# Turning the probabilities on VectorE, with small changes at both ends of a hybrid attention block

**Profiler page.** The page is one execution under the profiler, slowest core; times in us unless marked ns, Lnnn a source line. Parts: engine busy times, 40 slices in busy tenths (PEclk is TensorE's granted clock), DMA queues, the critical chain, the costliest instruction groups (busy, mean ns, idle before and its releaser), DMA issues.

```text
span 195.7 us, 3146 instructions; the slowest of 8 cores (193.3 to 195.7 us)
## 1 busy us (share of the span) xinstructions
PE 186.6 (95%) x1264; PEld 125.8 (64%) x1264; DVE 106.6 (54%) x230; ACT 68.9 (35%) x112; POOL 43.4 (22%) x71
## 2 busy tenths in 40 slices
PE   6699999999999999999999999999999999999990
PEld 6488888448843888885889998643433333566650
DVE  3574910497989999999996002042236336460014
ACT  2226424881469364214369334025102100130001
POOL 7400499401600999700010000000000000000000
PEclk9889999999999999999999999999999999999999
DMA  5999999999999999999999999999999999999401
GB/s 139 251 313 313 333 343 353 266 348 348 337 348 338 347 353 320 357 320 325 327 343 327 355 330 333 352 340 340 338 347 337 345 338 347 318 350 348 183 0 54
DMA packets 9170, 60.68 MB, mean 310 GB/s; under 512 B 1154, under 2 KB 1410, under 8 KB 2116
## 3 DMA queue, kind: packets, MB, share of 16 engines
q1 hardware_dynamic: 9008, 60.34, 92.3%
q10 hardware_dynamic: 148, 0.14, 0.2%
HBM read 60.22 MB, written 0.26 MB: 309 GB/s over the span
## 4 chain that ended last, share of the span: by engine, by line
PE 92%; DMA 3%; DVE 2%; ACT 1%; issue 0%; DVEq 0%
PE ps L555 27%; PE ps L722 13%; PE ps L457 10%; PE ps L459 9%; PE ps L458 9%; PE ps L535 4%; PE ps L536 4%; PE ps L529 4%; DMA first_raw<-in_first 3%; PE ps L646 2%; PE ps L686 1%; PE ps L703 1%; PE ps L674 1%; PE ps L583 1%; PE ps L610 1%; PE ps L490 1%
## 5 line engine op out<-in xcount | busy, mean ns | idle before, releaser
L555 PE MATMUL ps<-ring,x1T 128*64 128x512 f32 (+1 forms) x104 | 20.1, 528 | 0.1
L555 PE MATMUL ps<-more,x1T 128*64 128x512 f32 x88 | 20.1, 592 | 0.0
L1246 DVE TENSOR_TENSOR h_n<-ps,silu_n 64x512 f32<-64x512 f32 (+1 forms) x6 | 3.9, 650 | 22.6 <-ACT silu_n L1001 22.6
L1001 ACT ACTIVATE silu_n<-ps 64x512 f32<-64x512 f32 (+1 forms) x6 | 3.3, 552 | 33.0 <-PE ps L555 33.0
L555 PEld LDWEIGHTS ps<-ring,x1T 128*64 128x64 f32 x104 | 7.4, 137 | 11.6 <-issue 10.3
L1028 DVE TENSOR_TENSOR ring_lo<-ring,w_hi 128x2048 fp32r<-128x2048 f32 x6 | 13.7, 2286 | 1.6 <-ACT w_hi L807 1.5
L1253 DVE STREAM_TRANSPOSE hT<-h_n 32x128 f32<-32x128 f32 (+1 forms) x48 | 14.0, 292 | 0.8
L555 PE MATMUL ps<-ring,xo 128*64 128x512 f32 x64 | 14.2, 595 | 0.0
L1215 DVE BATCH_NORM_STATS2 stats<-ps 128x6 f32<-128x256 f32 x4 | 1.7, 432 | 22.6 <-PE ps L722 22.6
L555 PEld LDWEIGHTS ps<-more,x1T 128*64 128x64 f32 x88 | 6.3, 137 | 12.0 <-issue 12.0
L535 PE MATMUL ps<-xT_hi,hf_lo 128*128 128x512 f32 x32 | 13.1, 409 | 0.0
(11 more groups left out here) (192 smaller groups left out, 365.2 us busy)
## 6 DMA issues: line engine op xcount, KB each, us to landing
ring<-in_w_in SPq DMA_DIRECT2D x14, 1024.0 KB, 28.8
ring<-in_w_ffn SPq DMA_DIRECT2D x11, 1024.0 KB, 18.9
more<-in_w_ffn SPq DMA_DIRECT2D x11, 1024.0 KB, 18.5
ring<-in_w_down SPq DMA_DIRECT2D x6, 1024.0 KB, 28.4
more<-in_w_down SPq DMA_DIRECT2D x5, 1024.0 KB, 34.1
ring<-in_w_out SPq DMA_DIRECT2D x4, 1024.0 KB, 24.2
first_raw<-in_first SPq DMA_DIRECT2D x4, 512.0 KB, 7.8
first_raw<-in_first SPq DMA_DIRECT2D x2, 1024.0 KB, 13.6
```

The lines of the kernel that those rows point to most:

```text
L555: last = mm(ps[OWN * half:OWN * (half + 1), o_bank, 0:cols], stationary, raw(n)[:, (2 * kk + half) * cols:(2 * kk + half + 1) * cols], sta ...
```

**Old kernel.**

| | before |
|---|---|
| median of 3 runs | 197.06 us (196.78 to 198.53) |
| profiled execution | 197.44 us, span of its slowest core 195.7 us |
| spans of the 8 cores | 193.3 to 195.7 us |
| busy, slowest core | PE 186.6, DVE 106.6, ACT 68.9, POOL 43.4 us |
| chain that ended last | PE 92%, DMA 3%, DVE 2%, ACT 1% |
| DMA | 60.68 MB, mean 310 GB/s |
| first piece landed, first product on it | 6.93 us, 7.61 us |
| mean granted TensorE clock of a core | 0.991 to 0.998 |
| VectorE's last split ends, its next work begins | 106.8 us, 120.1 us |
| last product of the last down slab | near 190.5 us |
| GB/s in the last four of 40 slices of the span (4.9 us each) | 348, 183, 0, 54 |

**Task.**

```python
def reference(x, w_in, w_out, hg_lb_logits, hg_norm_g, ln1_g, ln1_b, w_gate, w_up, w_down, ln2_g, ln2_b):
    ...
        proj = x @ w_in[l]
        dq, dk, dv, iq, ik, iw, hq, hf, hi, hg = jnp.split(proj, pts, axis=-1)
        a = _dsa_attention(...)          # 8 heads of 64, 128 selected keys a query
        ...
        o = _hgrn2(...)                  # 4 heads of 128, chunks of 64
        o = o * lax.rsqrt(jnp.mean(jnp.square(o), axis=-1, keepdims=True) + RMS_EPS)
        r = o.reshape(B, S, HG_WIDTH) * hg_norm_g[l].astype(f32) * jax.nn.silu(hg.astype(f32))
        mix = jnp.concatenate([a, r.astype(x.dtype)], axis=-1) @ w_out[l]
        x = _layer_norm(ALPHA * x + mix, ln1_g[l], ln1_b[l])
        ff = (jax.nn.silu(x @ w_gate[l]) * (x @ w_up[l])) @ w_down[l]
        x = _layer_norm(ALPHA * x + ff, ln2_g[l], ln2_b[l])
```

**Patch.** The probabilities are turned by VectorE, in 16 block transposes that write `pT` directly, once the value products are done; TensorE's 16 turns through PSUM and ScalarE's four copies go. The four `weighted_values` now stand together behind `values`, the output slabs take the attention half first, and the turn of the recurrence's values stands behind the first output slab. There are 13 warming products in place of 11. The first array lies in memory piece by piece, so that each piece is contiguous. The last down slab comes in two transfers, each with one row tile for all columns, and its products run by row tiles.

```diff
-OUT_TILES = [4, 5, 6, 7, 0, 1, 2, 3]
+OUT_TILES = [0, 1, 2, 3, 4, 5, 6, 7]
...
                 elif before == TURNED:
-                    sp.wait_ge(pT_done, PAIRS)
+                    sp.wait_ge(pT_out, 1)
                 elif before is not None:
                     wait_used(sp, before)
...
+                if n == NS - 1:
+                    for c, landed in ((slice(0, 1024), slab_loaded[slot_of(n)]), (slice(1024, 2048), end_loaded)):
+                        sp.dma_start(raw(n)[:, c], slabs[name][row][:, c]).then_inc(landed, 16)
+                    return
...
-                sp.dma_start(first_raw[:, a:b, :], first[:, a:b, :]).then_inc(first_loaded[i], 16)
+                sp.dma_start(first_raw[:, a:b, :], first[0, P * 1024 * a:P * 1024 * b].rearrange("(p k c) -> p k c", k=b - a, c=1024)).then_inc(first_loaded[i], 16)
...
-            def turn_p(g):
-
-                pe.wait_ge(normed, g + 1)
-                pe.wait_ge(unit_out, OF_KIND["dv"][3] + 1)
-                if g >= 2:
-                    pe.wait_ge(pT_out, g - 1)
-                for j in range(TILES):
-                    last = turn(ps[:, 2 + g % 2, j * P:(j + 1) * P], probs[:, g, j * P:(j + 1) * P], ident[:])
-                last.then_inc(pT_done, 1)
-
             def weighted_values(g):
 
-                pe.wait_ge(pT_out, 2 * (g // 2) + 2)
+                pe.wait_ge(pT_out, 1)
...
+            def last_sums(n, rows):
+
+                for kk, stationary in enumerate(rows):
+                    if kk:
+                        pe.wait_ge(end_loaded, 16)
+                    else:
+                        wait_slab(pe, n)
+                    for part in range(2):
+                        for half in range(2):
+                            a = (2 * kk + half) * 512 + 256 * part
+                            last = mm(ps[OWN * half:OWN * (half + 1), SUM_BANK[1][part], 0:256], stationary, raw(n)[:, a:a + 256],
+                                      start=False, stop=kk == 1)
+                        if kk and part == 0:
+                            last.then_inc(sum_half, 1)
+                last.then_inc(slab_used, 1)
+
             def mix(i):
 
-                if i == 0:
-                    pe.wait_ge(masked, PAIRS)
+                if i < 2:
+                    pe.wait_ge(aT_out, i + 1)
+                elif i == 2:
                     pe.wait_ge(r_step, 1)
-                if i >= 2:
-                    pe.wait_ge(aT_out, i - 1)
-                sums(0, OUT0 + i, [(hgT if i < 2 else aT)[:, kt % 4, :] for kt in OUT_TILES[2 * i:2 * i + 2]], i == KT // 2 - 1)
+                sums(0, OUT0 + i, [(aT if i < 2 else hgT)[:, kt % 4, :] for kt in OUT_TILES[2 * i:2 * i + 2]], i == KT // 2 - 1)
 
             pe.wait_ge(ident_ready, 1)
-            keep_warm(11)
+            keep_warm(13)
...
-            turn_p(0)
-            turn_p(1)
             open_sums(0)
             values()
-            turn_p(2)
-            turn_p(3)
-            weighted_values(0)
-            weighted_values(1)
+            for g in range(PAIRS):
+                weighted_values(g)
+            mix(0)
             turn_values()
-            weighted_values(2)
-            weighted_values(3)
-            mix(0)
             mix(1)
...
-                sums(1, DOWN0 + q, [hT[:, f, :] for f in (2 * q, 2 * q + 1)], q == NDOWN - 1)
+                rows = [hT[:, f, :] for f in (2 * q, 2 * q + 1)]
+                if q < NDOWN - 1:
+                    sums(1, DOWN0 + q, rows, False)
+                else:
+                    last_sums(DOWN0 + q, rows)
...
-            def turned_p(g):
-                act.wait_ge(pT_done, g + 1)
-                cp(pT[:, g, :, :].rearrange("p j q -> p (j q)"), ps[:, 2 + g % 2, :]).then_inc(pT_out, 1)
...
+            dve.wait_ge(normed, PAIRS)
+            dve.wait_ge(dv_done, TILES - 1)
+            dve.wait_ge(unit_done, OF_KIND["dv"][3] + 1)
+            for q in range(4):
+                for i in range(4):
+                    ins = V.transpose(out=pT[32 * q:32 * (q + 1), :, :, 32 * i:32 * (i + 1)],
+                                      in_=probs[32 * i:32 * (i + 1), :, :].rearrange("p g (j k) -> p g j k", k=P)[:, :, :, 32 * q:32 * (q + 1)])
+            ins.then_inc(pT_out, 1)
...
+        both = np.concatenate([hf, context.reshape(SEQ, KT, P).transpose(2, 1, 0)], axis=2)
+        pieces = np.concatenate([both[:, a:b].reshape(-1) for a, b in FIRST]).reshape(1, -1)
         halves = context.reshape(TILES, P, 2, 512).transpose(2, 1, 0, 3).reshape(2, P, TILES * 512)
-        cores.append({"in_w_x": np.ascontiguousarray(halves), "in_first": np.concatenate([hf, context.reshape(SEQ, KT, P).transpose(2, 1, 0)], axis=2),
+        cores.append({"in_w_x": np.ascontiguousarray(halves), "in_first": pieces,
```

More of the change, by code:

```diff
@@ L362, in build @@
             sem(s) for s in ("qk_done", "masked", "exp_done", "rinv_done", "normed"))
-        pT_done, pT_out, pv_done, aT_out = sem("pT_done"), sem("pT_out"), sem("pv_done"), sem("aT_out")
+        pT_out, pv_done, aT_out = sem("pT_out"), sem("pv_done"), sem("aT_out")
         sum_half, ln_step, norm_dve, norm_act, shift_done, spread, pick_ready, g2_ready, rows_clear = (
@@ L368, in build @@
         silu_done, h_done, hT_out = (sem(s) for s in ("silu_done", "h_done", "hT_out"))
-        last_step, stored = sem("last_step"), sem("stored")
+        last_step, stored, end_loaded = sem("last_step"), sem("stored"), sem("end_loaded")
         block = ctx.enter_context(nc.Block())
@@ L951, in _ @@
             out_of(y[3])
-            turned_p(0)
-            turned_p(1)
             wait_used(act, VALUE0 + 1)
@@ L961, in _ @@
             nc.scalar.activation(o_rms[:], o_rms[:], ACT.Sqrt, scale=1.0 / P, bias=eps_rms[:, 0:1]).then_inc(rms_root, 1)
-            turned_p(2)
-            turned_p(3)
             for part in range(2):
```

**Effect.** The edit cost 10.2% of the run time.

| | before | changed |
|---|---|---|
| median | 197.09 us (196.78 to 198.53, 6 executions) | 217.14 us (216.22 to 217.78, 6 executions) |
| ratio | | 1.1023, 95% interval 1.0968 to 1.1078 |
| profiled execution, span of its slowest core | 197.44, 195.7 us | 217.56, 215.8 us |
| mean granted TensorE clock of a core | 0.991 to 0.998 | 0.855 to 0.861 on four cores, 0.992 to 0.999 on four |

The account below looks back on a forecast made before the run. TensorE was taken to bound the kernel where the change acts, holding 92% of the chain that ended last. From 197.06 us, 1.9 us for the turns and 1.0 us at the start were subtracted: 194.2 us, range 192.2 to 196.3.

Parts of the forecast that it names:

- the sum: Whole kernel: 197.06 us less 1.9 us for the turns and 1.0 us at the start, giving 194.2 us.
- both of its terms: The two savings subtracted from 197.06 us: 1.9 us for turns leaving TensorE, 1.0 us at the start.
- The turns leave TensorE and 1.9 us are kept: Middle stage: two groups of probability turns, 0.87 and 1.02 us, leave TensorE's chain; VectorE's transposes were to finish in time.
- the two smaller forms: VectorE transposes in the trace, 303 ns for 128 columns and 237 ns for 64, used to estimate 0.70 us each.
- the overlap to 0.62 us: Middle, on VectorE: neighbouring block transposes might overlap, costing 0.62 us each instead of 0.70 us.
- the thin margin: Middle: turned probabilities ready at 116.8 to 118.0 us, TensorE needing them at about 118.2 us, 0.2 to 1.4 us spare.
- The start brings 1.0 us: Start: two more warming products shorten TensorE's idle by 0.4 us, contiguous pieces may land sooner; 1.0 us, between 0 and 3.
- The last slab lands 4 us early, so the end is worth nothing: End: the last slab lands some 4 us ahead of its products, so two transfers and products by rows bring 0.
- The strongest way to slower: Middle: strided transposes cost 1.24 us each, end at 126.6 us, TensorE waits 8.4 us; time near 202.6 us.

**Why the prediction was wrong.**

**The main cause of the measured outcome is a stretch at a granted clock of 0.81 on pairs of cores, which comes to the kernel before as well.** In the profiled execution of the changed kernel cores 0, 1, 6 and 7 ran about 160 us at 0.81 and ended at 214.3 to 215.8 us, while cores 2 to 5, with the same program at full clock, ended at 192.3 to 194.1 us. The time is that of the slowest core, so four cores set it. The kernel before does the same: when it ran again, on one chip, 6 of its 7 executions took 219.4 to 219.9 us with pairs at a mean clock of 0.86, and the remaining one 196.56 us. On that chip, undoing the two more warming products, the new layout of the first array, or both, left it in place (217.4 to 217.8 us), and so did putting the whole middle and end back (219.7 us). On another chip, with both kernels run in turn, some cores fell in 7 of 13 executions of the changed kernel and 18 of 37 of the kernel before. So no part of the change is needed for it.

What stays open is why, when the change was first measured, the changed kernel fell in all 6 executions and the kernel before in none of 6: if both were equally prone, that comes by chance once in 924 times. That the chip's condition differed between them was not shown. That the change raises the chance a little isn't excluded; a large effect is, on the chip with 7 of 13 against 18 of 37. On the one where the kernel before fell in 6 of 7, all 20 executions of the four variants fell, with each part of the change taken out in one or another; the whole change did not run there.

The electrical load of the products is a likely part of the trigger, not shown beyond doubt. With all weights zero, and the same instructions, none of 12 executions of the changed kernel fell, against 5 of 17 of the kernel before, run in turn with it; by chance alone that comes about once in 19 times. The load isn't enough by itself, as the same kernel on the same data fell in 7 of 13 executions. The Trainium skill, "TensorE: Matmul & The Clock Gate", section "Seeing it yourself", describes a peak-current limiter that takes a die to 13/16 of the clock (1.95 GHz) when several of its cores run dense products, and says that zero operands don't trip it. 13/16 is the 0.81 of the traces, and the run with zero weights agrees. The page has the whole die fall and stay down while the load lasts; in each of the five traces with fallen cores, pairs of cores fell while the other pair of their die stayed at 1.00, and they came back after some 160 us with TensorE still busy. The measurement decides: in these traces it is a stretch, on pairs.

**The step that failed first** was a missing one: the sum and the range, 192.2 to 196.3 us, held nothing for a fall of the clock in the body of the kernel on any core. They were built on one trace, in which all cores were at 1.00 through the body. What the runs showed in its place is a fall to 0.81 that costs a core 22 us on 193.

**At full clock the change is a gain of 0.9%, 1.7 us, not the forecast 2.9.** With both kernels on one chip and all cores at full clock, the changed kernel took 194.95 us in the median and the kernel before 196.5 to 196.7 us, ratio 0.9909 (0.9861 to 0.9957). By the mean of the cores, which is steadier than the slowest of eight, it gained 1.5 us (193.82 to 192.35). That 194.95 lies near the forecast 194.2 doesn't confirm the sum, as both of its terms were too large. Point by point:

- *The turns leave TensorE and 1.9 us are kept.* The forecast moved TensorE's turns of the probabilities to 16 block transposes on VectorE, with 0.2 to 1.4 us to spare. The removal is right; the size was partly lost to two later waits. The block transposes cost 0.70 us each as estimated from the two smaller forms, but their starts lie 0.72 us apart, so the overlap to 0.62 us that one end of the forecast assumed did not come, and the 16 took 11.45 us. TensorE came to them 11.1 us after they began (on core 2, at 116.2 after 105.1 us), where the forecast had 11.4, so the thin margin was used up: TensorE waited 0.2 to 0.7 us for them on 7 of the 8 cores of the changed kernel in its trace at full clock. On the fallen cores, where TensorE was slower and VectorE was not, there was no such wait, and the middle and end alone brought 2.1 us (core means, 217.58 to 215.44), which fits the 1.9 us stretched by the lower clock; at full clock they brought 1.2 us (193.87 to 192.64). In the trace at full clock the waits for the transposes, 0.47 us in the mean of the cores, and those for late slabs told below, 0.29 us, come to about the 0.7 us that is missing; this sum is an estimate.
- *The start brings 1.0 us,* by two more warming products and contiguous pieces of the first array. It brought nothing: with these two changes alone the cores took 193.80 us against 193.87 at full clock, and 217.57 against 217.58 where they fell. The reading came from the slowest core, which idled 2 us and fell to 0.50. In the same trace the seven other cores had a clock of 1.00 from 8 to 10 us and began their first product at 5.6 to 6.6 us; the next slowest core was only 0.8 us shorter, so even a full cure was worth no more. The forecast had the two products take 0.4 us; where they ran at their slowest they took 0.85 us (on core 3 the warming takes 4.77 us before and 5.62 us changed). The contiguous pieces chiefly removed late landings: in four traces with the new layout the latest core cast its first piece at 5.6 to 5.7 us, in four with the old at 5.2 to 6.9 us, while the mean of the eight cores came only 0.2 us sooner. Core 2 shows how the longer warming takes such a gain. Its timeline, before and changed (warming, first cast, first product):

```profile
1.58 4.68 PE L464 MATMUL ps<-ident 128*128 128x128 f32 x22 [1.58 <-POOL ident L1289]
5.41 0.43 DVE L1040 CAST xT_hi<-first_raw 128x512 fp32r<-128x512 f32 x1 [2.00 <-DMA first_raw<-in_first]
6.09 1.19 PE L529 MATMUL ps<-xT_hi,w_hi 128*128 128x512 f32 x4
```

```profile
1.58 5.92 PE L468 MATMUL ps<-ident 128*128 128x128 f32 x26 [1.58 <-POOL ident L1297]
4.20 0.43 DVE L1039 CAST xT_hi<-first_raw 128x512 fp32r<-128x512 f32 x1 [0.79 <-DMA first_raw<-in_first]
...
7.15 1.33 PE L533 MATMUL ps<-xT_hi,w_hi 128*128 128x512 f32 x4
```

  Here the data are 1.2 us earlier, and the first product is 1.1 us later, because it stands in the queue behind the warming; no other core shows as much of both. On the mean of the eight cores the first product began at 6.2 to 6.3 us in two traces of the kernel before and at 6.5 to 6.9 us in three with both changes of the start, but at 6.1 us with the new layout and 11 warming products. The times lean the same way, on the edge of the noise: with the middle and end changed and all else as before the cores took 192.64 us, with the new layout added 192.20 us, with the two warming products added instead 192.82 us.
- *The last slab lands 4 us early, so the end is worth nothing.* That was read from the slowest core alone. In the same trace four of the other seven cores had waited 0.2 to 1.0 us for a down slab. On cores at full clock the transfers end between 183 and 188 us in both kernels, so a TensorE that comes sooner runs into them. In the changed kernel core 1 waited for the last slab but one (timeline of TensorE, at full clock):

```profile
180.72 1.90 PE L716 MATMUL ps<-more,hT 128*64 128x256 f32 x16
184.14 1.95 PE L716 MATMUL ps<-more,hT 128*64 128x256 f32 x16 [1.52 <-DMA more<-in_w_down]
```

  Core 3 waited 0.8 us in the same execution, the other six not at all. What the split of the last slab is worth by itself was not tried; of the twelve cores at full clock in two traces of the changed kernel one waited for that slab itself, 0.4 us.
- *The strongest way to slower.* The forecast put the risk on the transposes at twice their price, 1.24 us each. They took 0.70 us, and the kernel became slower for a reason outside the sum.

**What to carry to other kernels.**

When a time moves by far more than any term of the sum, look at the span and clock of each core first: here four cores of eight ran as fast as before or faster, and four spent 160 us at a clock of 0.81, and the kernel before, run again beside the change, fell the same way. Read a start or an end on all cores, not on the slowest; what one core loses can be won back only down to the next. And where work goes from a full engine to an idle one, the saving lasts only up to the next producer, here VectorE's last transpose and then the stream of weights.

**What the runs showed of the hardware.**

- A third granted clock, 0.81, besides 1.00 and 0.50. In the five profiled executions with fallen cores it began at 11 to 15 us on cores 6 and 7 and at 39 to 41 us on cores 0 and 1, and each such stretch lasted about 160 us with TensorE busy before and after; cores 2 to 5 stayed at 1.00. In other executions, of which only mean clocks are known (mostly 0.86 or 0.93), cores 2 and 3 fell too, and once cores 4 and 5. In cost it was 22 us, less than 160 x 0.19 = 30 us: the plain float32 products of 512 columns went from 7.09 to 8.63 us for 32, but the products of the three passes, also of 512 columns, only from 0.23 to 0.26 us from start to start.
- On another chip the fallen cores nearly always had a mean clock of 0.93 and took 205 us in the kernel before and 204 us in the changed one, so how much time is lost differs between chips, or between moments.
- VectorE's block transpose of 32x512 float32 took 0.70 us in this kernel, whose access is in strided runs of 32 elements on both sides. The line through the 237 ns for 64 and 303 ns for 128 columns gives 0.70 us as well, so the strides cost nothing that these traces show.
